# Expert blocks of 96 slots in plain fp32 column strips instead of 128 slots in high and low parts

**Profiler page.** The page is one execution under the profiler, slowest core; times in us unless marked ns, Lnnn a source line. Parts: engine busy times, 40 slices in busy tenths (PEclk is TensorE's granted clock), DMA queues, the critical chain, the costliest instruction groups (busy, mean ns, idle before and its releaser), DMA issues.

```text
span 1622.5 us, 29115 instructions
## 1 busy us (share of the span) xinstructions
PE 1565.4 (96%) x12668; PEld 1352.2 (83%) x12668; DVE 1275.1 (79%) x1445; ACT 968.6 (60%) x1074; POOL 87.6 (5%) x71
## 2 busy tenths in 40 slices
PE   8998788999999999999999999999999999999997
PEld 7887777999998788788888888888888888888886
DVE  6785446986866447989888888988888898988885
ACT  2822224666440136767776776776776777677674
POOL 0006103000004400000000000000000000000000
PEclk9999998999995999999999999999999999999999
DMA  7330003544524335899799799799799799799792
GB/s 308 104 130 4 4 3 132 180 172 158 194 67 195 125 163 233 313 401 370 288 400 370 287 401 368 296 392 385 283 390 402 264 391 401 274 382 403 273 383 93
DMA packets 72783, 421.22 MB, mean 260 GB/s; under 512 B 5056, under 2 KB 5184, under 8 KB 37712
## 3 DMA queue, kind: packets, MB, share of 16 engines
q1 hardware_dynamic: 72304, 418.26, 66.5%
q0 software_dynamic: 352, 1.10, 0.2%
HBM read 418.29 MB, written 1.05 MB: 258 GB/s over the span
## 4 chain that ended last, share of the span: by engine, by line
PE 93%; DVE 2%; issue 2%; ACT 1%; POOL 1%; DMA 1%; SPq 0%; DVEq 0%; POOLq 0%
PE PS L1348 37%; PE PS L1361 19%; PE PS L1155 12%; PE PS L1271 3%; PE PS L783 2%; PE PS L1377 2%; PE PS L760 2%; PE PS L1237 2%; PE PS L1354 1%; PE PS L937 1%; PE PS L1143 1%; PE PS L804 1%; PE PS L954 1%; DVE LOA L1877 1%; PE PS L1249 1%
## 5 line engine op out<-in xcount | busy, mean ns | idle before, releaser
L1877 DVE TENSOR_TENSOR LOA<-EXA,WH 128x2048 fp32r<-128x2048 f32 x224 | 504.6, 2288 | 94.1 <-ACT WH L637 94.1
L637 ACT ACTIVATE WH<-EXA 128x2048 fp32r<-128x2048 f32 x224 | 417.1, 1910 | 5.6 <-DMA EXA<-in_wmoe 5.3
L1348 PE MATMUL PS<-WH,XGH 128*128 128x512 f32 x896 | 360.7, 403 | 0.0
L1348 PE MATMUL PS<-WH,XGL 128*128 128x512 f32 x896 | 350.6, 391 | 0.0
L1348 PE MATMUL PS<-LOA,XGH 128*128 128x512 f32 x896 | 349.9, 391 | 0.0
L1883 DVE TENSOR_TENSOR LOB<-EXB,WH 128x1024 fp32r<-128x1024 f32 x224 | 264.2, 1221 | 8.7 <-ACT WH L641 8.5
L641 ACT ACTIVATE WH<-EXB 128x1024 fp32r<-128x1024 f32 x224 | 224.1, 1051 | 0.0
L1348 PEld LDWEIGHTS PS<-WH,XGL 128*128 128x128 f32 x896 | 168.2, 188 | 35.8
L1348 PEld LDWEIGHTS PS<-WH,XGH 128*128 128x128 f32 x896 | 168.4, 188 | 33.3 <-DVE XGL L1975 1.8
L1348 PEld LDWEIGHTS PS<-LOA,XGH 128*128 128x128 f32 x896 | 168.8, 188 | 31.2
L1361 PE MATMUL PS<-WH,MHH 128*128 128x512 f32 x448 | 174.6, 390 | 3.8 <-DVE MHL L1971 3.8
(11 more groups left out here) (429 smaller groups left out, 2440.2 us busy)
## 6 DMA issues: line engine op xcount, KB each, us to landing
EXA<-in_wmoe SPq DMA_DIRECT2D x112, 2048.0 KB, 8.3
EXB<-in_wmoe SPq DMA_DIRECT2D x112, 1024.0 KB, 8.0
FRA<-in_wffn SPq DMA_DIRECT2D x22, 1024.0 KB, 6.0
RING<-in_wsq SPq DMA_DIRECT2D x16, 1024.0 KB, 5.0
FRB<-in_wffn SPq DMA_DIRECT2D x22, 512.0 KB, 3.8
GLUW<-in_wglu SPq DMA_DIRECT2D x8, 1024.0 KB, 13.4
LORA<-in_lora SPq DMA_DIRECT2D x1, 1536.0 KB, 19.4
CON<-in_con SPq DMA_DIRECT2D x1, 1156.0 KB, 21.7
```

Source lines behind the costliest of these rows:

```text
L637: act.activation(WH[:, n % 4, 0:NARROW], EXA[PAIR_SLOT[n // 2]][:, n % 2, :], ACT.Copy).then_inc(S("m_ahi"), 1)
L1348: mm = pe.matmul(PS[:, p % 2, :], x[:, k, :], w, start=k == 0 and m == 0, stop=k == KC - 1 and m == 2)
L1877: tt(LOA[slot][:, n % 2, :], EXA[slot][:, n % 2, :], WH[:, n % 4, 0:NARROW].bitcast(F32), ALU.subtract)\
```

**Old kernel.**

| what | value |
|---|---|
| median of three runs | 1623.14 us (1619.55 to 1624.29) |
| the profiled execution | span 1622.5 us, within the times of the three runs; a time of its own beside the span is not given |
| busy: TensorE, its weight loads, VectorE, ScalarE | 96%, 83%, 79%, 60% |
| chain that ended last, by engine | TensorE 93%, VectorE 2%, issue 2% |
| chain, gate and up matmuls (L1348) and down matmuls (L1361) | 37% and 19% |
| VectorE, low parts of gate and up weights (L1877) | 504.6 us busy |
| ScalarE, high parts of gate and up weights (L637) | 417.1 us busy |
| bytes moved by DMA | 421.22 MB, mean 260 GB/s |

**Task.**

```python
def moe_swiglu(x, router, w_gate, w_up, w_down):
    # x 256 x 1024; w_gate, w_up 8 x 1024 x 3584; w_down 8 x 3584 x 1024
    logits = xt @ router
    top_val, top_idx = lax.top_k(logits, 2)
    gates = jax.nn.softmax(top_val, axis=-1)
    ...
    def block_ffn(args):
        tok, gate, e = args
        xb = xt[tok]
        h = jax.nn.silu(xb @ w_gate[e]) * (xb @ w_up[e])
        return (h @ w_down[e]) * gate[:, None]
```

**Patch.** A block has 96 slots instead of 128, so an expert with 97 to 192 tokens gets two blocks. The high and low parts are gone: the weights go from the DMA's tiles straight into plain fp32 matmuls. The tokens' columns are cut into three pieces of 32, and each matmul takes one piece as a 128x32 stationary operand in one of TensorE's four column strips. Four items have twelve such pieces, which are dealt to three groups of four strips, so a block has 21 groups (7 times 3) instead of 14 pairs. Down works in the same way on three regions of four strips, with the fourth quarter of the output's columns on the fourth strip. Turns are four plain fp32 matmuls with the identity. The ring holds seven pairs of gate and up weights and seven items of down weights. The output is taken out of PSUM with extra copies (OQ), since the fourth quarter of the columns stands on other partitions.

```diff
-PAIR_SLOT = (0, 1, 2, 3, 0, 1, 2, 0, 1, 2, 0, 1, 2, 3)
+SLOTS = 96
+STRIPS = SLOTS // 32
+GROUPS = FM * STRIPS // 4
+RA, RB = 7, 7
+LAG = 3
+MORE = 5
+GU_BANK = (0, 1, 4)
...
+        EXA = [at(f"EXA{n}", [P, 2, NARROW], F32, o) for n, o in enumerate((r(0), r(16), r(32), 0, 16, 32, 48))]
+        EXB = [at(f"EXB{n}", [P, D], F32, o) for n, o in enumerate((r(48), r(52), r(72), r(76), r(96), r(100), 64))]
...
             def load_block(b, ex, first=False):
-                for p in range(NP + 1):
+                for p in range(NP + LAG):
                     if p < NP:
...
+                        if p >= RA:
+                            sp.wait_ge(S("m_gu"), pair_done(b, p - RA))
+                        elif not first:
+                            sp.wait_ge(S("m_gu"), pair_done(b - 1, p - RA + NP))
+                        elif p >= 3:
+                            sp.wait_ge(S("glu_used"), 2 * (p - 3) + 1)
                         load_a(b, p, ex)
...
+                    if p >= LAG:
+                        for i in (2 * (p - LAG), 2 * (p - LAG) + 1):
+                            if not first or i >= RB:
+                                sp.wait_ge(S("m_used"), b * FM + i - RB + 1)
+                            elif i == RB - 1:
+                                sp.wait_ge(S("glu_used"), NGLU)
+                            load_b(b, i, ex)
...
-            def hi_a(b, n):
...
-            def hi_b(b, n):
...
+            def gate(b, g):
+                act.wait_ge(S("m_gu"), b * GROUPS + g + 1)
...
+                act.activation(MSG[:, :], PS[:, GU_BANK[g % 3], 0:P], ACT.Silu).then_inc(S("m_silu"), 1)
+
+            def turned(b, g):
+                act.wait_ge(S("ht_ps"), b * GROUPS + g + 1)
+                act.activation(MHT[:, g % 3 * P:(g % 3 + 1) * P], PS[:, 7, 384:512], ACT.Copy).then_inc(S("m_ht"), 1)
...
-            def gate_up(b, p, turn_of=None):
-                pe.wait_ge(S("m_alo"), b * FM + 2 * p + 2)
+            def gate_up(b, g, turn_of=None):
+                quad, r = divmod(g, 3)
+                if r < 2:
+                    pe.wait_ge(*rows_in(b, 2 * quad + r))
                 for k in range(KC):
                     if k == KC // 2 and turn_of:
...
                         turn(*turn_of)
...
+                    for a in range(4):
+                        e, s = divmod(4 * r + a, STRIPS)
+                        mm = pe.matmul(PS[strip(a), GU_BANK[r], 0:T], XGT[:, k, strip(s)],
+                                       EXA[(2 * quad + e // 2) % RA][:, e % 2, k * T:(k + 1) * T], start=k == 0, stop=k == KC - 1,
+                                       tile_position=(0, 32 * a), skip_group_check=True)
+                mm.then_inc(S("m_gu"), 1)
+
+            def turn(b, g):
+                pe.wait_ge(S("m_mul"), b * GROUPS + g + 1)
+                for a in range(4):
+                    mm = pe.matmul(PS[strip(a), 7, 384:512], MHF[:, strip(a)], ident, start=True, stop=True,
+                                   tile_position=(0, 32 * a), skip_group_check=True)
+                mm.then_inc(S("ht_ps"), 1)
+
+            def down_region(i, r, start, stop):
+                for a in range(4):
+                    quarter, s = (r, a) if a < STRIPS else (STRIPS, r)
+                    mm = pe.matmul(PS[strip(a), 2 + r // 2, r % 2 * 256:(r % 2 + 1) * 256],
+                                   MHT[:, i % 4 * SLOTS + 32 * s:i % 4 * SLOTS + 32 * s + 32],
+                                   EXB[i % RB][:, quarter * 256:(quarter + 1) * 256], start=start and r != 1, stop=stop,
+                                   tile_position=(0, 32 * a), skip_group_check=True)
                 return mm
...
+            def downs_after(b, g):
+                pe.wait_ge(S("m_ht"), b * GROUPS + g + 1)
+                quad, r = divmod(g, 3)
+                for i in ((0,), (1,), (2, 3))[r]:
+                    down(b, 4 * quad + i)
...
-            def lo_a(b, n):
...
-            def lo_b(b, n):
...
+            def last_quarter(n):
+                dve.tensor_copy(OQ[strip(n), :], flat(PS[:, 2:4, :])[96:128, n * 256:(n + 1) * 256]).then_inc(S("o_q"), 1)
```

More of the change, by code:

```diff
@@ L209, in build @@
         E32 = at("E32", [P, 32], F32, off=r(115) * 1024 + 384)
[L212 to L227, removed]
@@ L228, in build @@
-        SQE = at("SQE", [P, KC, T], F32, r(100))
+        EXA = [at(f"EXA{n}", [P, 2, NARROW], F32, o) for n, o in enumerate((r(0), r(16), r(32), 0, 16, 32, 48))]
+        EXB = [at(f"EXB{n}", [P, D], F32, o) for n, o in enumerate((r(48), r(52), r(72), r(76), r(96), r(100), 64))]
+        SEL = at("SEL", [P, 2, SLOTS], F32, r(70))
+        SELT = at("SELT", [SLOTS, T], F32R, r(71))
+        MSG = at("MSG", [P, P], F32, r(104))
+        MHF = at("MHF", [P, P], F32, off=r(104) * 1024 + 512)
+        MHT = at("MHT", [P, FM // 7 * SLOTS], F32, r(105))
@@ L229, in build @@
+        XTOK = at("XTOK", [P, 2, D], F32, r(56))
+        XGT = at("XGT", [P, KC, SLOTS], F32, r(64))
+        OH = at("OH", [SLOTS, D], F32R, r(80))
+        OL = at("OL", [SLOTS, D], F32R, r(84))
+        OQ = at("OQ", [SLOTS, D // 4], F32, r(88))
+        SQE = at("SQE", [P, KC, T], F32, r(0))
         HG = at("HG", [P, KC, T], F32, r(80))
         RT = at("RT", [P, 2, 16, 16], F32, r(109))
-        POS = at("POS", [P, 2, 16], F32, r(111))
-        GAT = at("GAT", [P, 2, 16], F32, off=r(111) * 1024 + 128)
@@ L233, in build @@
[L233 to L236, removed]
+        POS = at("POS", [P, 2, 24], F32, r(111))
+        GAT = at("GAT", [P, 2, 24], F32, off=r(111) * 1024 + 192)
+        GSL = at("GSL", [SLOTS, 1], F32, off=r(111) * 1024 + 384)
+        GCOL = at("GCOL", [P, 2, 1], F32, off=r(111) * 1024 + 416)
@@ L237, in build @@
+        META = at("META", [1, 28], I32, off=r(111) * 1024 + 448)
+        OV = at("OV", [P, 14, 8], F32, off=r(111) * 1024 + 576)
         IDX = at("IDX", [P, 2, 8], U32, r(112))
@@ L262, in glu_in, with rows_in, down_in, pair_done @@
             return S(f"f{part}_in{t % 2}"), 16 * (NFFN // 2 + 1)
[L264 to L273, removed]
+        def rows_in(b, p):
+            return S(f"ma_in{p % RA}"), (b * (NP // RA) + p // RA + 1) * 16
+        def down_in(b, i):
+            of_ring, turn = i % RB, (b * (FM // RB) + i // RB + 1) * 16
+            if of_ring < NRING:
+                return S(f"f_in{of_ring}"), turn + glu_in(of_ring)[1]
+            return S(f"mb_in{of_ring}"), turn
+        def pair_done(b, p):
+            return b * GROUPS + 3 * (p // 2) + 2 + p % 2
+        strip = lambda q: slice(32 * q, 32 * q + 32)
         ROUNDS = {4: (0, 0), 5: (0, 2), 6: (None, 0), 8: (1, 0), 9: (1, 2), 10: (2, 0), 11: (2, 2), 12: (3, 0), 13: (3, 2)}
@@ L340, in load_a, with load_b @@
                 two = wmoe[bass.ds(ex * FM + 2 * p, 2)].rearrange("e p c -> p e c")
[L341 to L345, removed]
+                sp.dma_start(EXA[p % RA][:, :, :], two[:, :, 0:NARROW]).then_inc(rows_in(b, p)[0], 16)
+            def load_b(b, i, ex):
+                one = wmoe[bass.ds(ex * FM + i, 1)].rearrange("e p c -> p (e c)")
+                sp.dma_start(EXB[i % RB][:, :], one[:, NARROW:WIDE]).then_inc(down_in(b, i)[0], 16)
             def load_block(b, ex, first=False):
-                for p in range(NP + 1):
+                for p in range(NP + LAG):
                     if p < NP:
[L350 to L353, removed]
-                        load_a(b, p, ex)
[L355 to L360, removed]
+                        if p >= RA:
[4 more added lines that the diff above has]
+                            sp.wait_ge(S("glu_used"), 2 * (p - 3) + 1)
+                        load_a(b, p, ex)
+                    if p >= LAG:
[5 more added lines that the diff above has]
+                            load_b(b, i, ex)
             sp.wait_ge(S("yq_ps"), KC)
@@ L383, in root @@
                 act.activation(NT[:, 0:QT], NT[:, 0:QT], ACT.Sqrt).then_inc(S("n_std"), 1)
+            act.sem_inc(S("o_hi"), 1)
             act.wait_ge(S("padded"), 1)
@@ L674, in turned @@
[L674 to L698, removed]
@@ L700, in steps @@
-            def steps(b, first, last):
-                for p in range(NP):
-                    step(b, p, first, last)
+            def gate(b, g):
+                act.wait_ge(S("m_gu"), b * GROUPS + g + 1)
+                if g > 0 or not isinstance(b, int) or b > 0:
+                    act.wait_ge(S("m_mul"), b * GROUPS + g)
+                act.activation(MSG[:, :], PS[:, GU_BANK[g % 3], 0:P], ACT.Silu).then_inc(S("m_silu"), 1)
+            def gathered(b):
+                act.wait_ge(S("xg_ps"), b + 1)
+                act.activation(flat(XGT[:, halves[1], :]), PS[:, 6, 0:4 * SLOTS], ACT.Copy).then_inc(S("xg_act"), 1)
@@ new lines, in turned, with out_high @@
+            def turned(b, g):
+                act.wait_ge(S("ht_ps"), b * GROUPS + g + 1)
+                act.activation(MHT[:, g % 3 * P:(g % 3 + 1) * P], PS[:, 7, 384:512], ACT.Copy).then_inc(S("m_ht"), 1)
+            def out_high(blocks):
```

(236 more changed lines are left out.)

79 lines of the change are left out of this document (15 added, 64 removed).

**Predicted.** TensorE was taken as the bound: 113 us of records plus 9 to 10 us small work, about 122.5 us a block, saves 17 us over eight; first block saves 3 us, end costs 2 us. Forecast 1605 us, between 1575 and 1670.

**After the run.** The edit saved 1.7% of the run time.

The changed kernel takes 1594.85 us (median of four, 1591.8 to 1596.15), the kernel before 1622.12 us beside it (median of four): the ratio is 0.9834, with a 95% interval of 0.9817 to 0.9850, so 27 us less. The profiled execution of the change took 1591.8 us, span 1590.0 us.

A forecast was written before the change was run, and what follows sets the result against it.

The forecast's parts named there:

- TensorE sets the order before and after: Expert stage: TensorE, busy 139.90 of 140 us before, stays the limit; DMA needs 113 us a block, still under TensorE.
- The price of a record in a strip: Expert matmuls after the change: 56 ns per 256-column record, between 0.055 us and 61 ns; 113 us a block.
- A quarter of the whole array's price: Expert matmuls: four strips at once make a record cost a quarter of 0.220 us, 0.055 us, so 110.9 us a block.
- The price of a one-pass matmul before: Expert stage before the change: 504 products of 512 columns at 0.230 us each, 115.7 us of a 124.6 us block.
- The small work: Gather, turns, scatter and gates in each expert block: from 8.9 us to 9 to 10 us, more turns, a cheaper gather.
- The first block: First expert block, where the chain runs through the splitting into high and low parts: 3 us less without it.
- The end: End of the kernel: more small copies cost about 2 us back.
- The way to a slower time: Expert strips: excess grows with columns, 61 ns a record, 133 us a block, kernel about 1690 us; slower overall had 0.30.
- One more block of an expert with over 96 tokens: Expert stage: an expert exceeding 96 slots adds a block, kernel about 1725 us; called less likely than the strips' excess.

**Why the prediction was right, and which of its terms were wrong.**

The main cause of the 27 us is the price of the same streamed work on TensorE: 0.227 us for a one-pass matmul of 512 columns before, 0.216 us for four plain fp32 records of 256 columns, one in each strip, after. A plain fp32 matmul of 256 columns shows as two records in the trace, and a block has 2016 records, that is 504 times four, where it had 504 one-pass matmuls. The price before is read from the start of twelve down matmuls to the start of what follows them, 2.72 us:

```profile
1010.75 0.39 PE L1361 MATMUL PS<-WH,MHH 128*128 128x512 f32 x1
...
1013.47 0.39 PE L1348 MATMUL PS<-WH,XGH 128*128 128x512 f32 x1
```

After, 48 down records take 2.59 us, 54.0 ns each, so four take 0.216 us. That is 504 x 0.011 = 5.5 us a block. A block became 3.0 us shorter (124.6 to 121.6 us), since the small work (turns, gather, scatter, gates, and idle time of TensorE) grew by about 2.5 us; eight blocks make 24 us, and with about 3 us less in the first block and 2 us more at the end that is 25 of the 27 us.

The lower price comes with plain fp32 records of 256 columns and not with the strips. With gate and up alone put back on the whole array, in plain fp32 and with 96 slots, a record behind another one took 0.216 us too (sixteen records 3.63 us, eight 1.90 us). What the strips do is fill the array: that kernel needed 448 records of 0.216 us a block for gate and up, 96.8 us instead of 72.5 us, because a quarter of the array's columns stood empty, and it lost about 10 us more a block in changes between strips and whole array. It took 1868.1 us.

The other parts of the change don't explain the gain. With the splitting of the weights left out of the kernel before, VectorE and ScalarE fell to the same low load, a block still took 124.6 us, and the kernel 1615.48 us, 4.3 us less than the kernel before on that chip. With 96 slots alone, on the whole array in one-pass matmuls, it took 1628.28 us, 8.5 us more.

Point by point:

- TensorE sets the order before and after: right. It is busy 139.03 of 140 us in a window of the stage after, with VectorE and ScalarE at a tenth.
- The price of a record in a strip, taken as 56 ns (between a quarter of 0.220 us on the whole array and 61 ns scaled from matmuls of 63 columns that an earlier stage has in strips): it was 54.0 ns. This term was mis-sized: 2016 x 2 ns = 4 us a block too dear, 32 us for the kernel. "A quarter of the whole array's price" was right, and the price was read 2% too high: 14.08 us / 64 records takes the time until the last record is through for its price. The kernel before also has 32 records of the same matmul in a row, and the 32 more take 14.08 - 7.17 = 6.91 us, 0.216 us each, a quarter of which is 54.0 ns:

```profile
554.12 7.17 PE L1271 MATMUL PS<-HN,GLUW 128*128 128x256 f32 x32
```

  The excess of the 63-column records did not grow with the columns, so scaling it added time that isn't there.
- The price of a one-pass matmul before, taken as 0.230 us from the first 24 of the first block: in the steady stage it is 0.227 us for down, and 0.229 us for gate and up behind a turn (eleven from 1008.23 to 1010.75 us). The small work before was therefore nearer 10 than 8.9 us a block.
- The small work, set at 9 to 10 us a block: it is 121.6 - 108.8 = 12.8 us. This term too was mis-sized, by about 3 us a block or 26 us, with the other sign, so the two errors nearly cancelled: 1605 us forecast, 1594.85 us measured. That closeness is partly luck. The 21 turns of 0.21 us take 4.5 us, and the gather got cheaper (3.57 to 2.64 us), as said. What was not foreseen is TensorE idle with no releaser, 10.7 us over the stage, and a rest of about 1 us a block. With the gather put back on the whole array that idle time went, and the kernel took 1586.47 us: a block became 0.9 us shorter though its gather took 1.1 us longer, so the idle time and what hung on it cost 2 us a block.
- The first block, 3 us less because the splitting goes: right as far as shown. With the splitting alone left out of the kernel before, the first block was 3.1 us shorter; in the changed kernel itself it wasn't separated from the rest.
- The end, 2 us more: right. From the start of the last down matmuls to the end it is 17.7 us (1572.27 to 1590.0), before 15.9 us (1606.57 to 1622.5). TensorE waits 1.79 us there for the low part of the output and 0.40 us for a turned tile.
- The way to a slower time, strips whose excess grows with the columns: not met. Counting a plain fp32 column as two one-pass columns, at the granted clock of 1.00 (2.4 GHz), a strip's record of 256 columns exceeds a quarter of 512 columns (53.3 ns) by under 1 ns; at 63 columns it took 15.1 ns, 2 ns over a quarter of 126 columns (13.1 ns).
- One more block of an expert with over 96 tokens: not met; there are eight gathers, as before.

What stays open: why a one-pass matmul of 512 columns takes 0.227 us where a plain fp32 record of 256 columns takes 0.216 us (no run separates the type from the length), and what keeps TensorE idle where no releaser shows.

**What to carry to other kernels.**

Where TensorE is full, count streamed columns before and after; if they are equal, the change is worth the difference in price of each matmul, times their number, and nothing that other engines are spared counts beyond the first block. Slot for slot, plain fp32 was the dearer way here: a product of 256 columns is two records, 0.43 us on the whole array, where its three one-pass products are half of three 512-column matmuls, 0.34 us. The work stayed equal only because a block went from 128 to 96 slots, which pays as long as no expert needs a further block. Fewer slots by themselves gained nothing; the column strips turned them into time, because the twelve pieces of four items fill all four strips. Read a price from the starts of matmuls, or from the difference between two long groups of them, and not from a group's length divided by its count. Strips quadruple the instructions: the gather, 128 short records in strips, was better as 32 on the whole array. But a change between strips and whole array has its own price, so don't mix them in a tight loop.

**What the runs showed of the hardware.**

- Fewer stationary columns made one-pass matmuls dearer, not cheaper: 512 columns take 0.230 us at 96 stationary columns, 0.227 us at 128. Plain fp32 records of 256 columns take 0.216 us at 96 and, in an earlier stage, at 128.
- A change between strips and whole array costs time: each run of whole-array records between work in strips takes 0.17 us beyond its records, and a turn in strips between whole-array matmuls 0.35 us instead of 0.21 us.
- TensorE can be idle with nothing that it waits for: 0.2 to 1.8 us around a burst of 128 records in 2.64 us. With 32 records for the same work in 3.74 us, slower by themselves, the block was 0.9 us shorter.
- The Trainium skill, page "TensorEngine Tiling (Array Packing)", section "Key Properties", says that different tiles can load weights and multiply in parallel. The traces agree: four records of 256 columns take 0.216 us in strips, as long as one on the whole array.
